# Twelve unsplit key columns of the route stage become split ones, with their low halves subtracted on the pool engine

### What is the reference?

```python
def peer(h, wq, subkeys, u_tab, v_tab):
    ...
        q = (hb @ wq).reshape(PEER_BLOCK, PEER_HEADS, 2, PEER_DKEY // 2)
        s = jnp.einsum('thsd,snd->thsn', q, subkeys).astype(jnp.float32)
        s1, i1 = lax.top_k(s[:, :, 0], PEER_TOPK)
        s2, i2 = lax.top_k(s[:, :, 1], PEER_TOPK)
        cand = (s1[..., :, None] + s2[..., None, :]).reshape(...)
        sc, ci = lax.top_k(cand, PEER_TOPK)
        ...
        idx = e1 * PEER_KEYS + e2
        gate = jax.nn.softmax(sc, axis=-1).astype(hb.dtype)
        u_sel = u_tab[idx]
        v_sel = v_tab[idx]
        act = jax.nn.gelu(jnp.einsum('td,thkd->thk', hb, u_sel), approximate=False) * gate
        return jnp.einsum('thk,thkd->td', act, v_sel)
```

### What was edited?

All of the last 20 columns are now split. For the twelve that were unsplit (`POOLED`) the pool engine does the subtraction and counts it on a semaphore of its own; the loads and TensorE wait for that one. The stores of the gate tiles stay on the pool engine's queue, and stand between its subtractions.

```diff
     WHOLE = {first + n for first in (PART + 2, LAST[0] + 2) for n in range(16, 24)}
-    WHOLE |= {LAST[1] + 2 + n for n in range(FREE) if n % 5 in (0, 2, 4)}
+    POOLED = [LAST[1] + 2 + n for n in range(FREE) if n % 5 in (0, 2, 4)]
     SPLIT = [n for n in range(COLUMNS) if n not in WHOLE]
     NUMBER = {n: m for m, n in enumerate(SPLIT)}
+    BY_DVE = {n: m for m, n in enumerate(n for n in SPLIT if n not in POOLED)}
...
+        def low_ready(n):
+            return (lp_ready, POOLED.index(n) + 1) if n in POOLED else (ul_ready, BY_DVE[n] + 1)
...
                     elif n >= RING:
-                        sp.wait_ge(ul_ready, NUMBER[n - RING] + 1)
+                        sp.wait_ge(*low_ready(n - RING))
...
             @block.gpsimd
             def _(pool):
-                for c in range(T // GATE_RUN):
-                    pool.wait_ge(g_read, (c + 1) * RUN)
-                    pool.dma_start(G[c], tiles[c % 2]).then_inc(stored[c % 2], 16)
+                for g in range(GROUPS_):
+                    for n in columns_of(g):
+                        if n in POOLED:
+                            pool.wait_ge(uh_ready, NUMBER[n] + 1)
+                            pool.tensor_tensor(ul[:, NUMBER[n] % 2], us[:, n % RING], uh[:, NUMBER[n] % 2], ALU.subtract).then_inc(lp_ready, 1)
+                    if g >= RUN and g % RUN == 0:
+                        pool.wait_ge(g_read, g)
+                        pool.dma_start(G[g // RUN - 1], tiles[(g // RUN - 1) % 2]).then_inc(stored[(g // RUN - 1) % 2], 16)
+                pool.wait_ge(g_read, GROUPS_)
+                last = GROUPS_ // RUN - 1
+                pool.dma_start(G[last], tiles[last % 2]).then_inc(stored[last % 2], 16)
...
                     else:
-                        pe.wait_ge(ul_ready, NUMBER[n] + 1)
+                        pe.wait_ge(*low_ready(n))
...
                 def column(n):
-                    if n in WHOLE:
+                    if n in WHOLE or n in POOLED:
                         return
```

More of the change, by code:

```diff
@@ L1549, in stage_route @@
             "loaded", "fh_ready", "f_ready", "uh_ready", "ul_ready", "s_psum", "s_out", "r_psum", "r_read", "r_free"))
+        lp_ready = sem("lp_ready")
+        def low_ready(n):
+            return (lp_ready, POOLED.index(n) + 1) if n in POOLED else (ul_ready, BY_DVE[n] + 1)
         gt_ready, ex_ready, e_ready, e_psum, e_read, a_ready, b_ready, g_psum, g_read, ch = (sem(n) for n in (
```

### What does the profiler show before the change?

The page is one execution under the profiler, slowest core; times in us unless marked ns, Lnnn a source line. Parts: engine busy times, 40 slices in busy tenths (PEclk is TensorE's granted clock), DMA queues, the critical chain, the costliest instruction groups (busy, mean ns, idle before and its releaser), DMA issues. The chain is left out here.

```text
span 3156.1 us, 52460 instructions
## 1 busy us (share of the span) xinstructions
PE 2991.1 (95%) x18304; PEld 2472.4 (78%) x18305; DVE 2328.7 (74%) x3596; ACT 1731.9 (55%) x2186; POOL 56.8 (2%) x61
## 2 busy tenths in 40 slices
PE   7999898999999999989889988799999999999999
PEld 3688546998888999977759976688888888888887
DVE  3665863789788666666645566698998999998998
ACT  3444402335533444446324464378888888888886
POOL 0000000000000000000000000000000000000000
PEclk9999899999999999999889998899999999999999
DMA  7562052444687666643135331399999999999995
GB/s 268 209 230 77 20 227 63 148 155 167 251 264 238 206 213 208 213 133 125 55 137 190 120 126 37 111 412 412 383 373 375 372 384 364 378 385 363 387 370 217
DMA packets 228409, 739.01 MB, mean 234 GB/s; under 512 B 23783, under 2 KB 60056, under 8 KB 225432
## 3 DMA queue, kind: packets, MB, share of 16 engines
q1 hardware_dynamic: 222936, 705.01, 60.7%
q0 software_dynamic: 4160, 27.79, 2.9%
q10 hardware_dynamic: 1152, 4.19, 0.3%
HBM read 707.55 MB, written 29.36 MB: 233 GB/s over the span
## 5 line engine op out<-in xcount | busy, mean ns | idle before, releaser
L3872 DVE TENSOR_TENSOR moe_lo<-moe_raw,moe_hi 128x1024 fp32r<-128x1024 f32 x756 | 887.5, 1221 | 66.6 <-ACT moe_hi L3699 47.6
L3699 ACT ACTIVATE moe_hi<-moe_raw 128x1024 fp32r<-128x1024 f32 x756 | 791.5, 1062 | 154.9 <-PE moe_pB L3632 88.1
L3632 PE MATMUL moe_pB<-moe_hi,moe_hEh 128*128 128x512 f32 x1008 | 399.2, 396 | 0.3 <-DVE moe_hEl L3937 0.3
L3632 PE MATMUL moe_pB<-moe_hi,moe_hEl 128*128 128x512 f32 x1008 | 393.1, 390 | 0.0
L3632 PE MATMUL moe_pB<-moe_lo,moe_hEh 128*128 128x512 f32 x1008 | 392.7, 390 | 0.0
L3632 PEld LDWEIGHTS moe_pB<-moe_hi,moe_hEl 128*128 128x128 f32 x1008 | 189.3, 188 | 41.0
L3632 PEld LDWEIGHTS moe_pB<-moe_hi,moe_hEh 128*128 128x128 f32 x1008 | 189.3, 188 | 39.3 <-issue 1.7
L3632 PEld LDWEIGHTS moe_pB<-moe_lo,moe_hEh 128*128 128x128 f32 x1008 | 189.5, 188 | 37.7
L3650 PE MATMUL moe_pB<-moe_hi,moe_ah 128*128 128x512 f32 x504 | 197.1, 391 | 5.6 <-DVE moe_al L3881 5.6
L1941 PE MATMUL exp_pO<-exp_vh,exp_ah 128*128 128x512 f32 x512 | 200.1, 391 | 1.7 <-DVE exp_al L2026 1.7
L1941 PE MATMUL exp_pO<-exp_vl,exp_ah 128*128 128x512 f32 x512 | 200.0, 391 | 0.0
(11 more groups left out here) (812 smaller groups left out, 6643.5 us busy)
## 6 DMA issues: line engine op xcount, KB each, us to landing
moe_raw<-in_moe_w SPq DMA_DIRECT2D x758, 512.0 KB, 6.8
value_ring<-in_peer_v SPq DMA_DIRECT2D x128, 512.0 KB, 4.3
key_ring<-in_peer_u SPq DMA_DIRECT2D x64, 512.0 KB, 3.6
exp_us<-in_peer_u SPq DMA_DIRECT2D x64, 512.0 KB, 5.7
inp_w<-in_w_mod SPq DMA_DIRECT2D x48, 512.0 KB, 6.1
inp_w<-in_w_tiles SPq DMA_DIRECT2D x40, 512.0 KB, 5.8
gates<-route_big POOLq DMA_DIRECT2D x8, 2048.0 KB, 7.7
exp_gs<-gates SPq DMA_DIRECT2D x32, 512.0 KB, 5.6
```

The lines of the kernel that those rows point to most:

```text
L3632: i = pe.matmul(pB[:, kind], l[:, kd], m[:, n % HALVES, ns], start=kd == 0 and x == 0, stop=kd == KD - 1 and x == 2)
L3699: act.activation(hi[:, n % HALVES], raw[:, n % RING], ACT.Copy).then_inc(hi_ready, 1)
L3872: dve.tensor_tensor(lo[:, n % HALVES], raw[:, n % RING], hi[:, n % HALVES], ALU.subtract).then_inc(lo_ready, 1)
```

### What were the times without the change?

| | us |
|---|---|
| three runs | 3157.82, 3165.51, 3165.54 |
| median | 3165.51 |
| the profiled execution: time, span | 3157.82, 3156.1 |
| TensorE busy (share of span) | 2991.1 (95%) |
| VectorE busy | 2328.7 (74%) |
| ScalarE busy | 1731.9 (55%) |
| pool engine busy | 56.8 (2%) |

### What did the forecast say?

TensorE (111.0 of 113 us) and VectorE (104.6) bound the last part almost equally. Undisturbed 3 to 5 us come off; against it VectorE loses 12 us, mostly taken by idle time, so likeliest level: 3166 us, range 3153 to 3182.

### What happened to the run time?

Run time went up by 0.77%.

| | before | after |
|---|---|---|
| median, us | 3163.77 (4 runs, 3157.82 to 3165.54) | 3184.96 (4 runs, 3183.10 to 3190.09) |
| ratio after to before | | 1.0077, 95% interval 1.0061 to 1.0094 |
| profiled execution: time, span | 3157.82, 3156.1 | 3190.09, 3188.0 |

The kernel became 0.77% slower, about 21 us by the medians. The two profiled executions are the fastest run of before and the slowest of after, so their spans differ by more, 31.9 us. What belongs to the change is read from landmarks around the last part of the route stage: VectorE's first one-hot row, the start of ScalarE's copy of the last column's scores, and the first matmul of the next stage.

A forecast was written before the change was run, and what follows sets the result against it.

The forecast's parts named there:

- A split column is 0.51 us cheaper on TensorE, 6.1 us for twelve.: Last part of the route stage: a column holds TensorE 2.95 us split, 3.46 unsplit; twelve columns give 6.1 us.
- VectorE is nearly as full as TensorE, so of that only some 3 to 5 us would reach the end, if nothing disturbed it.: Last part of the route stage: VectorE waits only 6.4 us for TensorE, so undisturbed some 3 to 5 us come off.
- A subtraction takes 2.0 to 3.2 us.: Pool engine: one subtraction of 1024 elements estimated at 2.0 to 3.2 us, from nearby operations of 1469 and 1583 ns.
- The latency is hidden except in the final three columns, about 1 us.: Low halves are wanted two or more TensorE blocks later; only the final three columns lose about 1 us with hand-over.
- Half of 2.0 us per subtraction, 12 us in all, would be lost by VectorE, and its idle time would take most of that.: Pool operations may hold up VectorE's two-tensor operations: 12 us lost, mostly taken by idle time; likeliest end level.
- The strongest way to a slower end: Every subtraction stops VectorE for its whole 2.0 us: 128 us against 113, so 3181 us; slower had chance 0.30.
- the level end: The likeliest end: the whole kernel's time stays within 0.3%, chance 0.59.
- the upper bound of 3182: Upper end of the forecast range for the whole kernel's time, 3153 to 3182 us.

### Why was the prediction wrong?

The main cause of the slower kernel, 3184.96 us against 3163.77, is that the pool engine's subtraction and VectorE shut each other out: ten subtractions met VectorE's one-hot rows and cost them 20.2 us together (88.8 us in all against 68.6), on an engine that had been idle for only 8.4 us of 113. Two runs show it from both sides. With the subtractions left out and all else of the change kept, the last part of the stage fell from 147.4 to 124.2 us (129.5 in the kernel before) and the time to 3162.46, level with the kernel before (3161.29). With ten such subtractions added to the kernel before, and no column split, the rows cost 87.4 us and the kernel was 0.66% slower (interval 0.44 to 0.88%).

- **A split column is 0.51 us cheaper on TensorE, 6.1 us for twelve.** This fits: with the subtractions left out the last part was 5.3 us shorter than before.
- **VectorE is nearly as full as TensorE, so of that only some 3 to 5 us would reach the end, if nothing disturbed it.** Right: with the subtractions left out, and the last store issued ahead of the wait for the last column, the kernel took 3160.89 us against 3164.85, 4.0 us less (interval 0.01 to 0.23%).
- **A subtraction takes 2.0 to 3.2 us.** Right: 2.4 us undisturbed, 2.55 to 3.34 where it had to wait for a VectorE operation that began before it.
- **The latency is hidden except in the final three columns, about 1 us.** Right: TensorE waited once for a subtraction of the pool engine, 1.0 us, ahead of the last column.
- **Half of 2.0 us per subtraction, 12 us in all, would be lost by VectorE, and its idle time would take most of that.** This is the step that failed, in both its parts. The loss was 20.2 us. Only the operations with two tensors in SBUF (1.22 us each) were expected to be held up, and no reason was given for the half; the rows, which take one tensor and two scalars, are held too. In the changed kernel no two-tensor operation was stretched (1.20 to 1.22 us), while the groups of rows that met a subtraction mostly took 4.2 to 4.4 us in place of 2.13: 2.0 us for each of the ten on average, not 1.0. And idle time took little: VectorE's waits for TensorE among the rows fell from 6.4 to 3.8 us, by 2.6. So 17.6 of the 20.2 us went through, and the last part grew by 17.9. Why the other 3.8 us of waiting stayed is not shown.
- **The strongest way to a slower end: every subtraction stops VectorE for its whole 2.0 us, and the time is 3181 us.** This was the mechanism, and its 15 us for the last part are near the 17.9 measured, in part by luck: it let all twelve subtractions stop VectorE (23.5 us; twelve times 2.0 is 24.0), of which two came after the last row, and it let all of VectorE's idle time be used up, of which 2.6 us were. It was taken for less likely than the level end, and the upper bound of 3182 left no room for a second loss.
- **Not in the prediction: the last store.** The stores share the pool engine's queue with the subtractions. The last one waited behind the last subtraction and went out 4.6 us after its tile was done. In all eight traces the next stage starts 8.7 to 10.0 us after that store is issued; the pause between the stages grew from 1.7 to 5.5 us. With that store issued first the pause was 2.2 us, a step too small to show in the times (0.68% above the kernel before in place of 0.77). So 17.9 + 3.8 = 21.7 us, against 21.2 by the medians.

Was it the way into SBUF that they fought for? When the rows read their tensor from PSUM, none was stretched (at most 416 ns, against 3091 in the changed kernel), and the two-tensor operations, still reading SBUF, were, up to 2.66 us. So it is not that a busy pool engine slows VectorE whatever it does; it depends on where VectorE's operation reads. That kernel was no faster, 3184.39 us, since a group of rows from PSUM takes 2.63 us and not 2.13.

The Trainium skill, page "SBUF — State Buffer", section "Who interferes with whom", says that VectorE in a two-port mode, or with two SBUF inputs against a pool engine operation that reads SBUF, contends for one shared pair of ports, and that whichever issues first has it for the whole instruction; it lists `tensor_scalar` among the operations that can enter such a mode. The traces agree: rows from SBUF stand still (the longest took 3.09 us, 0.33 by itself), rows from PSUM do not, two-tensor operations do, and the subtraction itself waits where VectorE was first (3.19 us against 2.4). In which mode the rows ran, no trace shows. Had that list been read against the 104.6 us of VectorE's work, the half would have been a whole.

Less certain is the total of the run with ten subtractions added to the kernel before: the last part and the pause behind it grew by 16.3 us, while its median stands 24 us above the kernel before, whose runs in that comparison lay between 3156.62 and 3168.70. Where the rest lies is not shown.

### What carries over to other kernels?

An idle pool engine is no free second VectorE: before work is moved there, list which of VectorE's operations beside it read their tensors from SBUF, and if they follow each other almost without pause, charge VectorE nearly the whole duration of the pool engine's operation. Here that was 2.0 us of 2.4 for each subtraction that met the rows, while VectorE does the same subtraction in 1.21 us. So with all subtractions on VectorE the kernel took 3165.78 us against 3164.85 before, level, where the pool engine's version was 21 us slower. And where an engine's queue also issues the transfers that end a stage, compute put into that queue delays them: look at what stands ahead of the last one.

### What did the hardware show that was not expected?

- One 128x1024 fp32 subtraction takes 2.4 us on the pool engine and 1.21 us on VectorE. The Trainium skill, page "GPSIMD Engine Reference", section "4.1 Engine selection", gives about two times slower for operations with two inputs, and the trace agrees.
- Eight 128x128 `tensor_scalar` operations with two scalars cost 2.13 us from SBUF and 2.63 from PSUM, 0.06 us more for each row.
- The hold works in both directions: a subtraction that began 0.3 us into a VectorE operation on two tensors took 3.19 us, about as long as the rest of that operation and its own 2.4 us together.
